# RWKV chunks in a four-layer TensorE kernel: solve side of each head on the other partition half, solution and values stacked as 128-row operands

## The diff under test

A head's solve side (its inverse matrices, right-hand side and solution) is put on the partition half opposite to that head's keys, so that products cross the array's halves as well as following them, with results of both kinds in different PSUM banks. Values and solution then lie in one 128-row operand (`stackVU`), keys in another (`stackKB`) and the masked products in a third (`stackRO`), and `chunk_output` takes one 128-row matmul where it took two of 64 rows. The level copies of ScalarE and the masks of VectorE are split by half or by matrix. The diff, without the removed lines of the functions that are printed above (of each hunk only what is new stands here, with some context):

```diff
...
+        stackVU, stackKB, stackRO = ([scr[:, 3072 * i + 1024 * a:3072 * i + 1024 * a + 1024].rearrange("p (c e n) -> p c e n", e=2, n=64)
+                                      for i in range(2)] for a in range(3))
+        matKA = [scr[:, 6144 + 512 * i:6656 + 512 * i].rearrange("p (c n) -> p c n", n=64) for i in range(2)]
+        invX, invXT, matNT, RU = (scr[:, 7168 + 512 * i:7680 + 512 * i].rearrange("p (c n) -> p c n", n=64) for i in range(4))
...
+        rowsKB = seqV
         rowsV, rowsKB_dec = Tst, seqUV
...
+        V_BANK, KB_BANK, X0_BANK = (0, 4), ((1, 2), (6, 7)), ((1, 2), (6, 7))
+        MK_BANK, MB_BANK = ((6, 7), (2, 3)), ((3, 0), (0, 1))
...
+        XY_BANK, XT_BANK = (0, 1), (2, 3)
...
                 head_sums(CH - 1)
...
+                value_tokens(0)
                 after(rk_ready)
...
+                for g in range(2):
+                    key_tokens(0, g, (KT_,))
                 after(rk_ready)
                 spread_inverse(0)
                 after(mixed_ready)
...
                 for c in range(NCHUNK):
                     if c == 1:
                         after(mixed_ready, NCHUNK - 1)
...
+                    if c > 1:
+                        after(chunk_state_ready, 2)
                     if c:
+                        value_tokens(c)
+                    for g in range(2):
+                        key_tokens(c, g, (KT_, BT_) if c else (BT_,)).then_inc(chunk_tok_raw, 1)
+                    if c:
+                        after(invt_ready, 2)
+                    for g in range(2):
+                        if c == 0 and g == 1:
+                            after(chunk_tok_ready)
+                        chunk_matrices(c, g)
+                    if c:
+                        after(chunk_tok_ready)
                         for g in range(2):
                             chunk_rhs(c - 1, g)
                     chunk_inverse(c)
...
+            def value_tokens(c):
                 t = slice(RC * c, RC * c + RC)
                 for hp in range(CH):
...
+                    for e in range(2):
+                        last = nc.tensor.matmul(bank[V_BANK[min(c, 1)]][HALVES[e], 64 * hp:64 * hp + 64], W(V_)[:, hp, t],
+                                                ident[:, 64 * e:64 * e + 64], start=True, stop=True)
                 last.then_inc(chunk_tok_raw, 1)
...
+            def key_tokens(c, g, which):
                 t = slice(RC * c, RC * c + RC)
...
+                for q in range(4):
+                    for src in which:
+                        for e in range(2):
+                            at = HALVES[e if src == KT_ else 1 - e]
+                            last = nc.tensor.matmul(bank[KB_BANK[min(c, 1)][g]][at, 128 * q + 64 * e:128 * q + 64 * e + 64],
+                                                    W(src)[:, 4 * g + q, t], ident[:, 64 * e:64 * e + 64], start=True, stop=True)
+                return last
+
+            def chunk_matrices(c, g):
+
+                t = slice(RC * c, RC * c + RC)
+                for q in range(4):
+                    hp = 4 * g + q
+                    for src, banks_, cross in ((KT_, MK_BANK, 0), (BT_, MB_BANK, 1)):
+                        for e in range(2):
+                            r = HALVES[e]
+                            last = nc.tensor.matmul(bank[banks_[min(c, 1)][g]][HALVES[e ^ cross], 128 * q:128 * q + 128],
+                                                    W(src)[r, hp, t], work[r, RT_:AT_ + 1:AT_ - RT_, hp, t],
+                                                    start=True, stop=True)
+                last.then_inc(chunk_a_raw, 1)
...
+                after(chunk_tok_ready, 2)
                 for g in range(2):
...
                     after(inv_start)
                     for q in range(4):
                         hp = 4 * g + q
                         for r in HALVES:
...
+                            last = nc.tensor.matmul(bank[X0_BANK[min(c, 1)][g]][r, 64 * q:64 * q + 64], invXT[r, hp, :], ident64[r],
                                                     start=True, stop=True)
                     last.then_inc(inv_raw, 1)
+                if c:
+                    for g in range(2):
+                        chunk_solve(g)
                 for l in range(1, LADDER):
                     for g in range(2):
                         after(inv_ready)
+                        if l == 1:
+                            if c:
+                                after(chunk_a_ready)
+                            elif g == 0:
+                                after(chunk_a_ready, 2)
                         for q in range(4):
                             hp = 4 * g + q
...
+                            for e in range(2):
+                                x_at, y_at = HALVES[1 - e], HALVES[1 - e if l == 1 else e]
+                                last = nc.tensor.matmul(bank[XY_BANK[g]][y_at, 256 + 64 * q:320 + 64 * q], matNT[x_at, hp, :],
+                                                        invX[x_at, hp, :], start=True, stop=True)
                         last.then_inc(invy_raw, 1)
                     if c:
...
                         if l in (2, 3):
                             chunk_output(c - 1, l - 2)
                     elif l <= NCHUNK:
+                        if l == 1:
+                            after(chunk_a_ready, 2)
                         if l == 2:
                             after(mixed_ready)
                         after(seq_rows_ready)
                         spread_inverse(l)
                     for g in range(2):
                         after(invy_ready)
+                        if l == 1:
+                            if c:
+                                after(chunk_a_ready)
+                        else:
+                            after(invt_ready)
                         for q in range(4):
                             hp = 4 * g + q
                             for w in range(0 if l < LADDER - 1 else 1, 2):
...
+                                for e in range(2):
+                                    r = HALVES[1 - e if l == 1 else e]
+                                    to = HALVES[1 - e if w == 0 or l == LADDER - 1 else e]
+                                    y, xt = Yc[r, hp, :], invXT[r, hp, :]
+                                    last = nc.tensor.matmul(bank[(XT_BANK if w else XY_BANK)[g]][to, 64 * q:64 * q + 64],
                                                             y if w else xt, xt if w else y, start=True, stop=True)
                         last.then_inc(inv_raw, 1)
...
+                    after(invt_ready)
                     after(chunk_state_ready)
                 for q in range(4):
                     hp = 4 * g + q
                     for i in range(2):
...
+                        for e in range(2):
+                            r = HALVES[e]
+                            last = nc.tensor.matmul(bank[RU_BANK[g]][HALVES[1 - e], 64 * q:64 * q + 64],
+                                                    matKA[c % 2][r, hp, :] if i else W(AT_)[r, hp, t],
+                                                    stackVU[c % 2][r, hp, e, :] if i else T64[r, hp, :],
                                                     start=(i == 0), stop=(i == 1), skip_group_check=True)
                 last.then_inc(chunk_r_raw, 1)
...
             def chunk_output(c, g):
                 t = slice(RC * c, RC * c + RC)
...
+                vu, kb, ro = stackVU[c % 2], stackKB[c % 2], stackRO[c % 2]
                 after(chunk_u_ready)
                 for q in range(4):
                     hp = 4 * g + q
...
+                    for r in HALVES:
+                        nc.tensor.matmul(bank[OS_BANK[g]][r, 64 * q:64 * q + 64], T64[r, hp, :], W(RT_)[r, hp, t],
+                                         start=(q == 0), stop=False, skip_group_check=True)
+                for q in range(4):
+                    hp = 4 * g + q
+                    for e in range(2):
+                        nc.tensor.matmul(bank[OS_BANK[g]][HALVES[e], 64 * q:64 * q + 64], vu[:, hp, e, :], ro[:, hp, e, :],
+                                         start=False, stop=True, skip_group_check=True)
+                    for e in range(2):
+                        last = nc.tensor.matmul(bank[OS_BANK[g]][HALVES[e], 256 + 64 * q:256 + 64 * q + 64], kb[:, hp, e, :],
+                                                vu[:, hp, e, :], start=False, stop=True, skip_group_check=True)
                 last.then_inc(chunk_os_raw, 1)
...
+                def inverse_out(g, dst, ready, banks_):
+                    return nc.scalar.copy(dst[:, 4 * g:4 * g + 4], bank[banks_[g]][:, 0:256].rearrange("p (c n) -> p c n", n=64)).then_inc(ready, 1)
+
                 for c in range(NCHUNK):
...
+                    f = min(c, 1)
+                    after(chunk_tok_raw)
+                    for e in range(2):
```

(110 more changed lines are left out.)

16 lines of the change are left out of this document (removed).

## What the kernel has to compute

```python
def rwkv7_mix(u, shift_prev, S0, p, v_first, vres):
    ...
    seq = tuple(jnp.moveaxis(t, 1, 0) for t in (r_h, w_h, k_h, v_h, -kk, kk * a_h))

    def step(S, inp):
        r_t, w_t, k_t, v_t, a_t, b_t = inp
        sa = jnp.einsum('bhvk,bhk->bhv', S, a_t)
        S = S * w_t[:, :, None, :] + sa[..., None] * b_t[:, :, None, :] + v_t[..., None] * k_t[:, :, None, :]
        return S, jnp.einsum('bhvk,bhk->bhv', S, r_t)

    S, o = lax.scan(step, S0.astype(f32), seq)
    ...
```

## Baseline

| what | before |
|---|---|
| device time, median of 3 (range) | 3055.4 us (3048.14 to 3057.18) |
| profiled execution: its own time, its span | 3043.91 us, 3042.3 us |
| busy share of PE, PEld, DVE, ACT | 95%, 89%, 55%, 38% |
| chain that ended last, by engine | PE 90%, DVE 6%, ACT 2% |
| granted clock, mean | 0.967 |
| first RWKV layer: starts of the token turns of chunks 1, 2, 3 (L1129 x96) | 426.09, 456.12, 486.16 us |
| from 426 to 452 us: PE busy, DVE busy, ACT busy | 25.34, 9.87, 7.88 us |

### Profiler output for the unedited kernel

The page is one execution under the profiler, slowest core; times in us unless marked ns, Lnnn a source line. Parts: engine busy times, 40 slices in busy tenths (PEclk is TensorE's granted clock), DMA queues, the critical chain, the costliest instruction groups (busy, mean ns, idle before and its releaser), DMA issues.

```text
span 3042.3 us, 64001 instructions
## 1 busy us (share of the span) xinstructions
PE 2905.1 (95%) x28541; PEld 2708.2 (89%) x28541; DVE 1681.6 (55%) x2501; ACT 1170.9 (38%) x1748; POOL 257.9 (8%) x343
## 2 busy tenths in 40 slices
PE   8998999999999997999999898999999999999998
PEld 7996778799999985999999888799999967887997
DVE  5646353666565546665564673456566455545654
ACT  4433222344444324543443553144444342224442
POOL 1010001200000102000000011300000100021001
PEclk9999999899999998999999899899999999998998
DMA  7442401254653745344644332264554523013541
GB/s 253 145 141 100 154 30 31 60 168 133 201 162 127 243 167 184 125 153 150 192 143 140 127 119 82 63 193 140 175 169 131 167 99 112 30 35 79 171 134 61
DMA packets 333703, 402.33 MB, mean 132 GB/s; under 512 B 14778, under 2 KB 287567, under 8 KB 333069
## 3 DMA queue, kind: packets, MB, share of 16 engines
q1 hardware_dynamic: 320912, 355.99, 36.3%
q0 software_dynamic: 12592, 43.45, 4.9%
HBM read 384.83 MB, written 14.57 MB: 131 GB/s over the span
## 4 chain that ended last, share of the span: by engine, by line
PE 90%; DVE 6%; ACT 2%; DMA 1%; issue 1%; POOL 0%; SPq 0%; ACTq 0%; DVEq 0%; POOLq 0%
PE banks L882 22%; PE banks L884 21%; PE banks L883 21%; PE banks L915 2%; PE banks L1191 2%; PE banks L1030 2%; PE banks L973 1%; PE banks L995 1%; PE banks L1170 1%; PE banks L1147 1%; PE banks L1232 1%; PE banks L1274 1%; PE banks L1129 1%; ACT work L2037 1%; DVE h L2380 1%
## 5 line engine op out<-in xcount | busy, mean ns | idle before, releaser
L882 PE MATMUL banks<-h_hi,w_hi 128*128 128x288 f32 x2816 | 838.0, 298 | 7.2 <-DVE h_lo L2387 6.4
L2395 DVE TENSOR_TENSOR w_lo<-ring,w_hi 128x2048 fp32r<-128x2048 f32 (+1 forms) x304 | 611.2, 2011 | 412.4 <-ACT w_hi L1958 412.3
L883 PE MATMUL banks<-h_hi,w_lo 128*128 128x288 f32 x2816 | 831.9, 295 | 0.0
L884 PE MATMUL banks<-h_lo,w_hi 128*128 128x288 f32 x2816 | 829.1, 294 | 0.0
L1958 ACT CAST w_hi<-ring 128x2048 fp32r<-128x2048 f32 (+1 forms) x304 | 511.4, 1683 | 592.8 <-PE banks L884 555.8
L882 PEld LDWEIGHTS banks<-h_hi,w_hi 128*128 128x128 f32 x2816 | 528.5, 188 | 10.4 <-issue 5.7
L884 PEld LDWEIGHTS banks<-h_lo,w_hi 128*128 128x128 f32 x2816 | 531.4, 189 | 0.0
L883 PEld LDWEIGHTS banks<-h_hi,w_lo 128*128 128x128 f32 x2816 | 529.7, 188 | 0.4
L882 PE MATMUL banks<-hid_hi,w_hi 128*128 128x288 f32 x1408 | 416.1, 296 | 0.0
L883 PE MATMUL banks<-hid_hi,w_lo 128*128 128x288 f32 x1408 | 415.4, 295 | 0.0
L884 PE MATMUL banks<-hid_lo,w_hi 128*128 128x288 f32 x1408 | 414.3, 294 | 0.0
(11 more groups left out here) (571 smaller groups left out, 4329.8 us busy)
## 6 DMA issues: line engine op xcount, KB each, us to landing
ring<-in_ffn_w_gate SPq DMA_DIRECT2D x88, 1024.0 KB, 5.4
ring<-in_ffn_w_up SPq DMA_DIRECT2D x88, 1024.0 KB, 8.0
ring<-in_ffn_w_down SPq DMA_DIRECT2D x64, 768.0 KB, 4.6
ring<-in_ffn_w_down SPq DMA_DIRECT2D x64, 640.0 KB, 5.8
ring<-in_rwkv_w_rkv SPq DMA_DIRECT2D x24, 1024.0 KB, 7.3
ring<-in_gdn_w_in SPq DMA_DIRECT2D x16, 1024.0 KB, 6.6
ring<-in_attn_w_qkv SPq DMA_DIRECT2D x12, 1024.0 KB, 7.4
ring<-in_rwkv_w_o SPq DMA_DIRECT2D x8, 1024.0 KB, 6.2
```

Of the source, the lines that this page charges most:

```text
L882: nc.tensor.matmul(out, w_hi_k, x_hi_k, start=start, stop=False)
L883: nc.tensor.matmul(out, w_lo_k, x_hi_k, start=False, stop=False)
L884: return nc.tensor.matmul(out, w_hi_k, x_lo_k, start=False, stop=stop)
L2395: nc.vector.tensor_tensor(w_lo[e][:, 0:k, :], raw, w_hi[e][:, 0:k, :], ALU.subtract).then_inc(w_lo_ready, 1)
```

## Timing with the edit

The edit saved 1.3% of the run time.

The changed kernel takes 3014.5 us (median of 4 runs, 3010.64 to 3018.96) where the kernel before took 3054.6 us: ratio 0.9873, 95% interval 0.986 to 0.9885, 40 us less. The forecast was 3033 us with a range of 3020 to 3053.

A forecast was written before the change was run, and what follows sets the result against it. TensorE was taken as the bound; 1.86 + 1.6 + 0.8 - 1.4, about 3 us in each of three chunks, 1.5 first, 1.9 last output: 12.5 us a layer, 25 for two, 22 after waits; 3033 us, range 3020 to 3053.

The forecast's parts named there:

- The failed step: Ladder: its matmuls stay at 29 ns as before, since even 8-column tiles took 36 ns, so the stream isn't the floor.
- The number behind that step: Ladder floor: even 8-column tiles were read as 9.30/256, 36 ns each, so the floor isn't the stream.
- Fewer, stacked output matmuls: chunk_output: 160 to 96 instructions a chunk, 64 fewer at 29 ns, 1.86 us gained; 128-row operands cost no more.
- Four quadrants in chunk_matrices: chunk_matrices: if four quadrants overlap, its 3.50 us falls towards 1.86, so 1.6 us a chunk gained.
- Smaller copies between levels: Ladder levels: smaller copies close part of the waits for the 0.59 us copy, about 0.8 us a chunk gained.
- A longer VectorE queue: Before the first level's mask: sixteen VectorE operations of about 0.42 us stall TensorE, 1.4 us a chunk lost.
- The way to slower named in advance: Quadrants sharing a row half exclude each other; 256 crossing ladder matmuls at 54 ns cost 6 us more a chunk, some 3075 us.

## Looking back

### Why the prediction was wrong

The direction was right, and each mechanism that was counted exists; the forecast of 22 us fell short of the measured 40 because of one term set to zero. Two of the other terms were too large.

**The cause of the outcome.** Two things account for most of the 40 us. The larger is that the ladder's products now cross the halves of the array as well as following them, so that four 64x64 quadrants work at once: with the ladder alone put back on the diagonal the kernel took 3039.4 us instead of 3014.5, and a steady chunk (one after the first, from its value turns to those of the next) 28.20 us instead of 25.45. The other is the stacked 128-row operand in the output: with 64-row matmuls in its place, as many as before the change and with the other half's share left out, the kernel took 3040.3 us and a chunk 27.84. The two differences in time, 24.9 and 25.8 us, are near equal, but the granted clock takes part in them: it averaged 0.963 in the runs of the changed kernel, 0.960 with the ladder on the diagonal and 0.9585 with the 64-row matmuls. At 2.1 us for each 0.001 of it (a line through the 73 runs whose clock is on record, with a level of its own for each kernel) they come to an estimated 19 and 16 us, and the 40 us themselves to 37, with a standard error of about 1.6 us each. By chunk the ladder's 2.75 us is ahead of 2.39. With both, and the crossing of chunk_matrices, taken back, it took 3058.2 us, a little over the kernel before. Why the mean clock differs between these kernels wasn't tried.

The steady chunk can be split at the first ladder level's second product. Mean of four chunks, us, from the starts in the timeline:

| stretch of a steady chunk | before | changed | ladder on the diagonal | nothing crossing, nothing stacked |
|---|---|---|---|---|
| value turns to the first level's second product | 11.23 | 11.34 | 11.32 | 12.16 |
| from there through four levels, output inside | 17.60 | 12.99 | 15.58 | 16.86 |
| rest, to the next value turns | 1.21 | 1.12 | 1.30 | 1.30 |

The step from the first column to the last is what the change does without crossing and stacking (+0.28 us a chunk). From there to the left, crossing in chunk_matrices and stacking give 2.12 us, and crossing in the ladder 2.75.

**The failed step: that the ladder would stay at 29 ns an instruction, as before.** Measured: 64 instructions in 1.09 us instead of 1.89, 17 ns each (15 inside the step), 2.75 us a chunk. The step rested on tiles with 8 columns costing no less than those with 64, from which the prediction took a floor on each instruction. The floor is real, but it belongs to the pair of quadrants: two instructions in 58 ns before, with 8 columns as with 64, and four in 58 ns with all quadrants in turn. It says how soon the same pair can be used again, not how fast the engine can issue. None of the rows that the prediction read has two 64x64 quadrants of the same row half at work, so they could not show the faster pace; the right conclusion was an open term of up to 0.9 us a step (1.89 us against half of it), four times a chunk, not zero. The same prediction let chunk_matrices gain from four quadrants and denied it to the ladder.

**The number behind that step was misread too.** The 36 ns for the tiles with 8 columns came from a row of 233 instructions in 9.30 us that was divided by 256: the stretch asked for had cut the group short, and whole it is 256 in 10.56 us, 41 ns each. And a part of it ran at a lower clock. Split by stretch, the kernel before shows 113 of these matmul instructions in 3.29 us at full clock, 29 ns each, and 130 in 6.00 us at 0.56, 46 ns each (an instruction across the cut counts in both; columns: stretch, length, busy time of PE, PEld, DVE, ACT, POOL, granted clock, DMA share, GB/s):

```profile
536.70:540.00 3.30, 3.29 (x113) 3.30 (x115) 3.30 (x1) 0.00 (x0) 3.30 (x4) 1.00 0.02 5
540.00:546.00 6.00, 6.00 (x130) 6.00 (x128) 4.93 (x4) 0.00 (x0) 0.44 (x1) 0.56 0.01 3
```

**Fewer, stacked output matmuls: 1.86 us a chunk (64 instructions at 29 ns).** The mechanism is right; the size depends on the rest of the kernel. Undone in the changed kernel it cost 2.39 us, but with the ladder on the diagonal it is worth only 1.28 (16.86 - 15.58). A 128-row matmul on half the columns costs what a 64-row one does, 29 ns, when neighbours alternate column halves. Some of what is missing may be at the two joins a chunk, where the first four 128-row instructions after 64-row ones take 0.27 us instead of 0.12. The Trainium skill, page "TensorE: Matmul & The Clock Gate", section "The mechanism", says that a weight load overlaps running matmuls only when the row group differs. Here all neighbours use all rows, a load takes 137 ns in the profile, and four pairs of load and matmul in 0.12 us show that the loads are hidden all the same: this case differs from that sentence, and the measurement decides.

**Four quadrants in chunk_matrices: 1.6 us a chunk.** The product itself did gain 1.7 us (64 instructions in 1.81 us instead of 3.50), but only half of it reaches the end. VectorE's masks start after the first half of the product, and the second half runs beside them: without crossing, the first half takes 1.92 us instead of 1.08, and the stretch up to the first level's second product 12.16 us instead of 11.32. So the term is 0.84 us. With only its loop order turned, which leaves some overlap, a steady chunk grew by 0.44 us.

**Smaller copies between levels: 0.8 us a chunk.** Right, as far as the runs can tell: the kernel with nothing crossing and nothing stacked has as many matmuls as the one before, on the same kind of quadrants, and takes 16.86 us for the four levels instead of 17.60, 0.74 less. It differs from the kernel before in the copies, the banks and the order of the output's matmuls, which weren't taken apart. In one chunk before, TensorE waited for the 0.59 us copy four times, 0.9 us in all; in a chunk of the kernel with nothing crossing it doesn't.

**A longer VectorE queue: 1.4 us a chunk lost.** The mechanism is right: in the changed kernel TensorE waits 1.1 us before the first level's second product and 0.6 us before the inverse starts. The price was lower: with nothing crossing, the stretch up to that product grew from 11.23 to 12.16 us, 0.93 more, and 0.15 of it is in the turns of values and keys (2.95 us instead of 2.80). What the changed kernel would take without the extra masks wasn't tried.

**The sum.** About 3 us a chunk was forecast and 4.59 measured in a steady one. Up to the first level's second product the forecast had 0.2 us gained (1.6 - 1.4), and 0.11 was lost (0.84 - 0.93, with rounding); in the four levels it had 2.66 gained (1.86 + 0.8), and 4.61 was measured: 0.74 for copies and banks, 1.28 for stacking, 2.59 for crossing in the ladder. The terms depend on the order in which they are taken, as stacking shows (1.28 or 2.39 us).

**The way to slower named in advance**, that quadrants sharing a row half exclude each other, did not happen: they work side by side, in the ladder (1.09 us a step instead of 1.89) as in chunk_matrices.

### What to carry to other kernels

Where small fp32 matmuls run at a steady pace on two quadrants of the array, ask whether half of them can be sent across: the same 64 instructions fell from 1.89 to 1.09 us, with no work removed. A pace that doesn't depend on the operand's width, here 29 ns with 8 and with 64 columns, can be a limit of the quadrants that the neighbours in the stream share; read it at full clock and with every instruction of the group inside the window. Two 64-row products that add up belong in one 128-row product, which cost the same 29 ns; and when a chain gets this much shorter, the masks beside it, here 1.7 us of waits a chunk, are the next limit. To price an edit worth a few microseconds, compare the same stretch in two traces: 0.4 to 0.5 us stood out in every chunk where the medians, moved by the clock, differed by 12 us for an edit worth 4.

### What the runs showed of the hardware

- Four quadrants in turn take an instruction every 15 ns for 64x64 fp32 tiles with 64 columns (40 started in 0.58 us), two one every 29 ns (56 in 1.63 us). Either way the same quadrant starts its next one after 58 ns, however many others work. With 128 columns it is 64 in 1.81 us against 64 in 3.50.
- On two quadrants, 8 columns cost as much as 64: 113 instructions in 3.29 us, 29 ns each, at full clock.
- Order inside the stream decides: eight crossing products and then eight following ones took 1.49 to 1.73 us, the same products alternating 1.09. Where such blocks meet they overlap: some of the later block start up to 0.17 us before the last of the earlier one (442.95 and 443.12 us).
- Waits that nothing in the trace explains ("issue") differ between the kernels, in no order that follows the pace: those over 0.2 us sum to 3.3 and 4.3 us in the two RWKV sections of the changed kernel, 2.1 and 2.0 before, and 0.4 and 0.6 with the ladder on the diagonal. What they wait for wasn't tried.
